# Eight-core hybrid decoder layer: start-up loads, first-tile order, dense groups and read-outs, and the weight fold moved between tiles

### Which function is being tuned?

```python
def hybrid_layer(h, rel_bias, norm_mix_g, w_in, pool_w, pool_scale, w_pool_br, sinks,
                 w_attn_br, w_out, norm_mlp_g, w_up, w_down):
    u = rms_norm(h, norm_mix_g)
    z = u @ w_in
    z_pool, z_q, z_k, z_v, z_gp, z_ga = jnp.split(z, [o1, o2, o3, o4, o5], axis=-1)
    pooled = multiscale_pool(z_pool)           # mean over 2/4/8/16 tokens, minus the token
    mixed = jnp.einsum("blgc,gcd->blgd", pooled, pool_w).reshape(B, L, POOL_WIDTH)
    y_pool = (mixed * pool_scale) @ w_pool_br
    y_attn = sliding_window_attention(q, k, v, sinks, rel_bias) @ w_attn_br
    merged = jax.nn.sigmoid(z_gp) * y_pool + jax.nn.sigmoid(z_ga) * y_attn
    h = h + merged @ w_out
    u2 = rms_norm(h, norm_mlp_g)
    h = h + jnp.square(jax.nn.relu(u2 @ w_up)) @ w_down
    return h
```

### Which lines change?

- Start: the scales are loaded ahead of x, and the four quarters of x are issued in two queues (SyncE and ScalarE). The halo load waits for the first piece of weights. The first weight piece is issued after the first quarter of x. TensorE starts its first z group chunk by chunk, and the halo groups stand behind the own ones.
- First tile: x of tile 1 is loaded after weight piece 6 and the tables after piece 9. GpSimd forms the squares of tile 1 ahead of issuing the last weight piece, which also waits for the tables. The mean squares of tile 1 and the exponentials of the tables come after gate group 8 instead of 11. Gate groups rotate through 8 banks instead of 5 (6 for the last tile).
- Slots: in slots 3 to 7 the order of z, q, k, v is changed; v groups 2 and 3 are read out by VectorE, through bank 0; VectorE reads out the `first` groups ahead of the product of the current scores and all `rest` groups ahead of the meta product. No pooling group stands in a slot any more.
- Fold: the 16 fold groups stand among the last 16 gate groups, one behind each, in banks 6 and 7; VectorE alone reads them out. The load of the folded weights, and behind it that of x for the residual, move behind the last store of gates.

```diff
--- before.py
+++ after.py
@@ -40,48 +40,37 @@
 SLOT = (((("z", 0), ("q", 0)), (("z", 1),)),
         ((("q", 1), ("z", 2)), (("q", 2),)),
         ((("z", 3), ("v", 0)), (("z", 4), ("r", 0))),
-        ((("z", 5), ("q", 3)), ()),
-        ((("z", 6), ("q", 4)), (("z", 7), ("v", 1))),
-        ((("k", 0), ("q", 5)), ()),
-        ((("k", 1), ("v", 2)), (("q", 6),)),
-        ((("v", 3), ("p", 0)), (("q", 7), ("p", 1), ("p", 2))))
+        ((("q", 3), ("z", 5)), ()),
+        ((("q", 4), ("z", 6)), (("v", 1), ("z", 7))),
+        ((("q", 5), ("k", 0)), ()),
+        ((("q", 6), ("v", 2)), (("k", 1),)),
+        ((("q", 7), ("v", 3)), ()))
...
-SLOT0 = (((("z", 0), ("q", 0)), (("z", 1),)),
-         ((("q", 1), ("z", 2)), (("q", 2),)),
-         ((("z", 3), ("v", 0)), (("z", 4),)),
-         ((("q", 3), ("z", 5)), ()),
-         ((("z", 6), ("q", 4)), (("z", 7), ("v", 1))),
-         ((("k", 0), ("q", 5)), (("r", 0),)),
-         ((("k", 1), ("v", 2)), (("q", 6),)),
-         ((("v", 3), ("p", 0)), (("q", 7), ("p", 1), ("p", 2))))
+SLOT0 = tuple((first, tuple(g for g in rest if g[0] != "r") + ((("r", 0),) if i == 5 else ()))
+              for i, (first, rest) in enumerate(SLOT))
 U_SLOT0 = {6: (0, 1, 2), 7: (3, 4, 5, 6, 7)}
-
-SLOT_C = tuple(((("c", 2 * i), ("q", i)),
-                (("z", i),) + more + (("c", 2 * i + 1),))
-               for i, more in enumerate(((), (), (), (("v", 0), ("k", 0)), (("v", 1), ("k", 1)), (("v", 2),), (("v", 3),), ())))
+SLOT_N = tuple((first, tuple(g for g in rest if g[0] != "r")) for first, rest in SLOT)
 
 _AYO = [("a", i) for i in range(8)] + [("y", i) for i in range(8)] + [("o", i) for i in range(8)]
 LAST = tuple(((_AYO[3 * i], _AYO[3 * i + 1]), (_AYO[3 * i + 2],)) for i in range(8))
-BANK = {(kind, j): 1 if kind in "qvr" else 0 for kind in "zqvkr" for j in range(8)}
-
-P_BANK = (0, 2, 3, 4, 0, 1, 2, 3)
-BANK.update({("p", c): P_BANK[c] for c in range(8)})
-BANK.update({("c", n): n % 2 for n in range(16)})
+BANK = {(kind, j): 1 if kind in "qr" or (kind == "v" and j < 2) else 0 for kind in "zqvkr" for j in range(8)}
+
+P_BANK = (2, 3, 4, 1, 0, 2, 3, 4)
...
 
 def slots_of(t):
-    return SLOT0 if t == 0 else LAST if t == NT - 1 else SLOT_C if t == NT - 2 else SLOT
...
-FIRST = (("r", 0), ("r", "h"),
-         ("z", 0), ("z", 2), ("z", 4), ("z", 6), ("z", "h0"), ("z", 1), ("z", 3), ("z", 5), ("z", 7), ("z", "h1"),
+    return SLOT0 if t == 0 else LAST if t == NT - 1 else SLOT_N if t == NT - 2 else SLOT
+
+
+
+FIRST = (("r", 0), ("z", 0), ("z", 2), ("z", 4), ("z", 6), ("z", 1), ("z", 3), ("r", "h"),
+         ("z", 5), ("z", 7), ("z", "h0"), ("z", "h1"),
          ("q", 0), ("q", 1), ("q", 2), ("q", 3), ("q", 4), ("q", 5), ("q", 6), ("q", 7),
          ("k", "h0"), ("k", "h1"), ("k", 0), ("k", 1), ("v", "h"), ("v", "m"), ("v", 0), ("v", 1), ("v", 2), ("v", 3))
 FIRST_BANK = {g: n % 6 for n, g in enumerate(FIRST)}
-Z_FIRST = (0, 2, 4, 6, "h0", 1, 3, 5, 7, "h1")
+Z_FIRST = (0, 2, 4, 6, 1, 3, 5, 7, "h0", "h1")
...
-        def pool_bank(t, c):
-            return P_BANK[c] if 0 < t < nt - 1 else (2, 3, 4, 0, 1, 2, 3, 4)[c]
+        def gate_bank(t, c):
+            return c % 8 if t < nt - 1 else c % 6
...
                     lhs = lambda kc: uTp[:, kc, 0:128]
                 else:
-                    e.wait_ge(v_uT, 8 * (j // 4 + 1) if t == 0 else uT_count(t))
+                    if t > 0 or j > 0:
+                        e.wait_ge(v_uT, 8 * (j // 4 + 1) if t == 0 else uT_count(t))
                     lhs = lambda kc: UTT[:, t % 2, kc, (j // 2) * 128:(j // 2 + 1) * 128]
                 take(bk)
-                group(bank(bk), 8, lhs, lambda kc: wz[:, half, kc, :], p_z)
+                for kc in range(8):
+                    if t == 0 and j == 0:
+                        e.wait_ge(v_uT, kc + 1)
+                    ins = e.matmul(bank(bk), lhsT=lhs(kc), rhs=wz[:, half, kc, :], start=(kc == 0), stop=(kc == 7))
+                ins.then_inc(p_z, 1)
...
-                freed[bk] = (a_v, 4 * t + b + 1)
+                freed[bk] = (a_v, 2 * t + b + 1) if b < 2 else (v_vb, 2 * t + b - 1)
 
             def pool_group(t, c):
-                bk = pool_bank(t, c)
+                bk = P_BANK[c]
...
-                bk = c % 5
+                bk = gate_bank(t, c)
...
-                e.wait_ge(a_v, 4 * (t + 1))
+                e.wait_ge(a_v, 2 * (t + 1))
+                e.wait_ge(v_vb, 2 * (t + 1))
...
-                freed[bk] = (v_cb, n // 2 + 1) if n % 2 == 0 else (a_cb, n // 2 + 1)
+                freed[bk] = (v_cb, n + 1)
...
 
             fb = FIRST_BANK
             mean_squares(0, fb["r", 0])
-            mean_squares(1, fb["r", "h"])
             e.wait_ge(d_w[0], 16)
-            for j in Z_FIRST[:5]:
+            for j in Z_FIRST[:4]:
                 z_group(0, j, fb["z", j])
             e.wait_ge(d_w[1], 16)
-            for j in Z_FIRST[5:]:
+            for j in Z_FIRST[4:]:
+                if j == 5:
+                    mean_squares(1, fb["r", "h"])
                 z_group(0, j, fb["z", j])
             for c in range(8):
                 if c % 2 == 0:
@@ -548,8 +544,8 @@
             for c in range(8):
                 pool_group(0, c)
             for c in range(16):
-                if c == 12:
-                    mean_squares(norm_no(1), 6)
+                if c == 9:
+                    mean_squares(norm_no(1), 7)
...
-                    elif kind == "p":
-                        pool_group(t + 1, j)
-                    elif kind == "c":
-                        cb_group(j, bk)
...
-                        if ("p", c) not in last_p:
-                            pool_group(t + 1, c)
+                        pool_group(t + 1, c)
                     values(t, 3)
                     for c in range(16):
                         gate_group(t + 1, c)
+                        if t + 1 == nt - 1:
+                            cb_group(c, 6 + c % 2)
...
-                e.activation(out=G[:, c, :], in_=bank(c % 5), func=AF.Sigmoid).then_inc(a_g, 1)
-
-            def fold(n, bk):
-
-                kc = n // 2
-                e.wait_ge(p_cb, n + 1)
-                if kc >= 2:
-                    e.wait_ge(d_cs[kc % 2], 16 * (kc // 2))
-                e.activation(out=cbs[kc % 2][:, 512:1024], in_=bank(bk), func=AF.Copy).then_inc(a_cb, 1)
+                e.activation(out=G[:, c, :], in_=bank(gate_bank(t, c)), func=AF.Sigmoid).then_inc(a_g, 1)
...
+            for q in (1, 3):
+                e.dma_start(out=xr[:, 2 * q:2 * q + 2, :], in_=xT_own[0, :, 2 * q:2 * q + 2, :]).then_inc(d_x[q], 16)
             e.wait_ge(g_set, 2)
...
-            for b in range(TB):
+            for b in range(2):
...
-                if c == 11:
-                    inv_rms(norm_no(1), bank(6), rsb)
+                if c == 8:
+                    inv_rms(norm_no(1), bank(7), rsb)
...
-                    elif kind == "c" and j % 2 == 1:
-                        fold(j, BANK[g])
                     elif kind == "r":
                         inv_rms(norm_no(t + 2), bank(BANK[g]), rsb)
-                    elif kind == "p" and j % 2 == 1:
-                        pooled(t + 1, j)
...
+            def v_copy(t, b, bk):
+                e.wait_ge(p_v, 2 + 4 * t + b + 1)
+                e.tensor_copy(out=Vr[:, kslot(1 + TB * t + b), :], in_=bank(bk)[:, 0:256]).then_inc(v_vb, 1)
...
+            e.wait_ge(a_rs, 2)
+            for half in range(2):
+                for k in range(8):
+                    n0 = 256 * half
+                    e.scalar_tensor_tensor(out=UTT[:, 0, k, n0:n0 + 256], in0=xr[:, k, n0:n0 + 256], scalar=scl[:, k:k + 1],
+                                           in1=rsb[:, n0:n0 + 256], op0=ALU.mult, op1=ALU.mult).then_inc(v_uT, 1)
+            for j in Z_FIRST[:4]:
+                z_copy(0, j, fb["z", j])
...
+            for j in Z_FIRST[4:6]:
+                z_copy(0, j, fb["z", j])
...
-            for j in Z_FIRST:
+            for j in Z_FIRST[6:]:
...
+            for b in range(2, TB):
+                v_copy(0, b, fb["v", b])
...
-            def fold(n, bk):
-
-                kc = n // 2
+            def fold(n):
+
+                kc, half = divmod(n, 2)
                 e.wait_ge(p_cb, n + 1)
-                if kc >= 2:
+                if kc >= 2 and half == 0:
                     e.wait_ge(d_cs[kc % 2], 16 * (kc // 2))
-                e.tensor_copy(out=cbs[kc % 2][:, 0:512], in_=bank(bk)).then_inc(v_cb, 1)
+                e.tensor_copy(out=cbs[kc % 2][:, half * 512:(half + 1) * 512], in_=bank(6 + n % 2)).then_inc(v_cb, 1)
...
                     mul_prev(t, i)
-                    mul_cur(t, i)
                     for g in first:
                         evict(g)
+                    mul_cur(t, i)
                     if i > 0 and i % 2 == 0:
                         attn_out(t, i // 2 - 1)
+                    for g in rest:
+                        evict(g)
                     if i % 2 == 0:
                         mul_meta(t, i // 2)
```

(73 more changed lines are left out.)

### What does the profiler show before the change?

The page is one execution under the profiler, slowest core; times in us unless marked ns, Lnnn a source line. Parts: engine busy times, 40 slices in busy tenths (PEclk is TensorE's granted clock), DMA queues, the critical chain, the costliest instruction groups (busy, mean ns, idle before and its releaser), DMA issues.

```text
span 1985.0 us, 27527 instructions; the slowest of 8 cores (1974.7 to 1985.0 us)
## 1 busy us (share of the span) xinstructions
PE 1902.8 (96%) x9946; PEld 860.3 (43%) x9946; DVE 598.1 (30%) x879; ACT 620.7 (31%) x1050; POOL 436.7 (22%) x416
## 2 busy tenths in 40 slices
PE   5899999999999899999999999999999999999998
PEld 2434444444443343444444444444444444444443
DVE  4153525234252426132142142132133123113202
ACT  2364545445454444220410410311311311221221
POOL 1443031230300000410600510420420330240240
PEclk9999999999999999999999999999999999999999
DMA  9927475483843193746736646656556555563451
GB/s 179 221 70 137 112 171 96 117 148 86 192 86 128 53 292 145 275 170 212 254 137 246 221 161 229 215 189 215 189 193 221 203 212 183 212 219 149 148 192 43
DMA packets 45698, 343.52 MB, mean 173 GB/s; under 512 B 4352, under 2 KB 4352, under 8 KB 25856
## 3 DMA queue, kind: packets, MB, share of 16 engines
q1 hardware_dynamic: 36480, 306.81, 44.5%
q0 software_dynamic: 9088, 34.95, 11.5%
HBM read 322.16 MB, written 75.50 MB: 200 GB/s over the span
## 4 chain that ended last, share of the span: by engine, by line
PE 86%; DMA 4%; ACT 4%; DVE 3%; issue 3%; POOL 0%; SPq 0%; ACTq 0%; DVEq 0%; POOLq 0%
PE ps L292 53%; PE ps L504 22%; PE ps L468 5%; DMA wA<-w_in 3%; PE ps L418 2%; PE ps L380 1%; DMA XZ<-xT_own 1%; ACT HID L673 1%; PE ps L409 1%; PE ps L478 1%; DVE XZ L837 1%; PE ps L352 1%; ACT HID L679 1%; ACT HID L687 1%; ACT HID L685 0%
## 5 line engine op out<-in xcount | busy, mean ns | idle before, releaser
L292 PE MATMUL ps<-UTT,wA 128*128 128x512 bf16 x3776 | 832.5, 380 | 14.6 <-DMA wA<-w_in 5.8
L292 PEld LDWEIGHTS ps<-UTT,wA 128*128 128x128 bf16 x3776 | 366.6, 98 | 466.5 <-issue 35.8
L1164 POOL TENSOR_TENSOR HID<-UTT 128x512 bf16<-128x512 f32 x256 | 280.8, 1101 | 951.6 <-ACT UTT L815 951.6
L504 PE MATMUL ps<-wA,HID 128*128 128x512 bf16 x2048 | 447.9, 379 | 0.0
L815 ACT ACTIVATE UTT<-ps 128x512 f32<-128x512 f32 x256 | 152.9, 597 | 638.8 <-PE ps L292 633.4
L504 PEld LDWEIGHTS ps<-wA,HID 128*128 128x128 bf16 x2048 | 199.2, 98 | 235.0
L292 PE MATMUL ps<-wA,UTT 128*128 128x512 bf16 (+1 forms) x768 | 155.0, 351 | 20.9 <-DVE XZ L837 8.4
L885 DVE TENSOR_TENSOR G<-ps,G 128x512 bf16<-128x512 f32 x56 | 38.7, 691 | 283.6 <-PE ps L292 283.6
L863 DVE TENSOR_TENSOR HID<-HID 128x1024 bf16<-128x1024 bf16 x62 | 44.9, 724 | 243.7 <-ACT HID L673 243.6
L468 PE MATMUL ps<-wA,QO 128*128 128x512 bf16 x512 | 113.8, 379 | 4.3 <-DVE QO L902 3.4
L697 ACT ACTIVATE G<-ps 128x512 bf16<-128x512 f32 x128 | 75.2, 597 | 129.2 <-PE ps L292 129.1
(11 more groups left out here) (108 smaller groups left out, 1202.3 us busy)
## 6 DMA issues: line engine op xcount, KB each, us to landing
wA<-w_up_bf SPq DMA_DIRECT2D x32, 2048.0 KB, 9.3
wA<-w_dn_bf SPq DMA_DIRECT2D x32, 2048.0 KB, 7.8
XZ<-xT_own SPq DMA_DIRECT2D x32, 512.0 KB, 7.7
gates_s<-G SPq DMA_DIRECT2D x16, 1024.0 KB, 12.6
XZ<-x_own SPq DMA_DIRECT2D x8, 2048.0 KB, 10.0
wA<-w_comb SPq DMA_DIRECT2D x8, 2048.0 KB, 15.4
wA<-w_out_bf SPq DMA_DIRECT2D x8, 2048.0 KB, 9.8
out<-XZ SPq DMA_DIRECT2D x32, 512.0 KB, 10.9
```

Of the source, the lines that this page charges most:

```text
L292: ins = e.matmul(out, lhsT=lhs(kc), rhs=rhs(kc), start=(kc == 0), stop=(kc == nk - 1))
L504: ins = e.matmul(bank(bk), lhsT=HID[:, kh * 16 + kc, b * 128:(b + 1) * 128], rhs=w[:, kc, :], start=(kh == 0 and kc == 0), stop=(kh == 1 a ...
L1164: e.tensor_tensor(out=HID[:, c, :], in0=rtmp[:, c % 4, :], in1=rtmp[:, c % 4, :], op=ALU.mult).then_inc(g_sq, 1)
```

### What were the times without the change?

| | |
|---|---|
| median of 3 runs | 1984.12 us (1983.16 to 2011.54) |
| profiled execution | 1986.61 us, span 1985.0 us on the slowest core |
| cores in the profile | 1974.7 to 1985.0 us, granted TensorE clock 0.994 to 0.999 |
| TensorE busy | 1902.8 us, 96% of the span |
| VectorE, ScalarE, GpSimd busy | 598.1, 620.7, 436.7 us |
| TensorE busy in 0-20, 20-40, 80-100, 100-120 us | 0.39, 15.38, 14.22, 17.05 us |
| TensorE busy in 240-340, 540-640, 640-740 us | 94.49, 92.85, 91.54 us |
| TensorE busy in 840-940, 940-1040 us | 99.70, 99.70 us |
| share of time of the DMA engines, 0-20, 20-40, 40-60, 60-80 us | 0.90, 1.04, 1.03, 0.98 |
| issue to landing (median): w_comb to SBUF, 2 MB, x8; w_dn, 2 MB, x32 | 15.4 us; 7.8 us |

### What was expected?

TensorE was taken to bound the kernel, with only 82.2 us without work to win: 1984 - 7 (tile 0) - 11 (slots) - 5 (fold) + 2 (read-back) = 1963, set to 1965 us for reappearing waits, range 1954 to 1976.

### What happened to the run time?

The edit hardly moved the run time (+0.48%).

The changed kernel took 1993.53 us (median of 5 runs, 1991.97 to 1995.79) against 1984.12 us: 1.0048 of the time before, with a 95% interval of 1.0032 to 1.0064. It is slightly slower, where 1965 us was forecast.

A forecast was written before the change was run, and what follows sets the result against it.

The forecast's parts named there:

- only idle time of TensorE can be won or lost: Whole kernel: TensorE is busy 1902.8 of 1985.0 us, no matmul goes, so only its 82.2 us without work can be won.
- a late read-back, late residual x: Last slots: read-back, residual x and output weights come late, 10 to 15 us of new waits, 1992 us; slower 0.01.
- Tile 0: Start and first tile: scales first, weight waits ended, tables' exponentials off the path to the first scores; 7 us won.
- the chain of squares: Start: VectorE waits until 12.38 us for the scales; with them first the chain ends 3 to 5 us sooner.
- the wait for weights: Tile 0: weight piece 10 no longer waits for the second x, ending the 5.78 us wait ahead of 90.63.
- Slots: Slots: read-outs go ahead of the product, winning 11 of 18.5 us of TensorE waits for z and v read-outs.
- Fold: Fold groups among the gates: the 5.5 us of waits for fold read-outs should go; 5 us won.
- Read-back: After the last gate: folded weights read back at about 729 us, wanted at 743.46; wait 0 to 4 us, 2 taken.
- the 2 us for reappearing waits: Whole kernel: some of the waits will reappear elsewhere, so the sum of 1963 us was set to 1965 us.

### Why was the prediction wrong?

**The main cause.** The change makes TensorE stop for 4.1 us at the pooling of tile 1, near 162 us. Its clock falls to half there on all eight cores, and in 11 of 17 executions one or two pairs of neighbouring cores, 5 to 8 us after the full clock has returned, fall to 0.81 of it for 159 to 162 us. The two cores lose some 28 us by that, and the time of the kernel is that of its slowest core. At 0.81 for 162.4 us, 162.4 x (1 - 0.81) = 31 us are lost if TensorE has work all the while. In the five executions of the result a pair fell every time. With the stop alone taken away, by forming five chunks of normalized x behind the pooling read-outs instead of ahead of them, no pair fell in 8 executions and the kernel took 1961.6 and 1962.4 us, 1.1% less than before the change. With a stop of 3.7 us put into the kernel before, pairs fell in 3 of 4 executions and it took 2007.9 us; without that stop a pair fell in 1 of 29.

**The step that failed: only idle time of TensorE can be won or lost.** The forecast took 1902.8 us of busy time as fixed and summed waits. That holds while the clock does. The waits that it listed against the change (a late read-back, late residual x) did not come; the one that came was of 4 us, which as a wait would have been small, and it changed the clock. Nothing in the forecast looked at which read-out stands behind which other work on VectorE once the pooling groups had left slot 7, although the order is in the diff: the read-out of the first pooling group now follows the five chunks of slot 7, 3.4 us. As a wait this term was worth 4.6 us; with the clock it was worth some 30.

**The stop, with the trace's own price, on a core that did not fall.** Tile 0's slots, pooling and gates, from the first meta scores of tile 0 to those of tile 1, take 85.94 us before and 88.77 us after on core 0; without the stop they take 84.21. So the stop costs 4.6 us by itself, 4.1 of idle time and the rest at half clock.

**Tile 0: 7 us were forecast, none came.** The forecast said that the chain of squares would end 3 to 5 us sooner and that the wait for weights would go. The chain ended 0.8 us sooner on core 0 (the mean squares at 18.80 instead of 19.61 us): with the scales ahead of x and x in two queues the first quarter of x lands at 10.2 instead of 5.7 us, so ScalarE begins later. Which of the two delays it was not tried. And the step left out a third queue, ScalarE's own program: the squares of the halo stand ahead of the inverse root that all z groups need, and the halo lands at 32.5 us. That cost 10 us of start. On core 0, the latest core before, they were won back because the wait for weights went and the gates ran through; over the eight cores the first meta scores came 2.7 us later on average (113.2 instead of 110.5 us). With the inverse root moved ahead, the first z group started at 21.7 us, 3.9 us sooner than before the change, but the first scores came only 2.5 us sooner than in the changed kernel as it is, for the last weight piece, held until the squares on GpSimd were done and the tables loaded, was 9.15 us late. With that hold gone too the first scores came at 96.6 to 99.5 us instead of 107.3 to 111.7. With the stop gone as well the first meta scores came at 102.6 us on average, 7.9 us sooner than before the change. So the 7 us were there, behind two waits by program order that the change itself brings.

**Slots: the right mechanism, a somewhat larger size.** 11 us were forecast of 18.5 us of waits for z and v read-outs. The five tiles from tile 1 on take 82.3 us each instead of 84.3 to 85.1 (core 0), 11.9 us in all, and the last tile's slots are 2.8 us shorter. Of the waits for z and v read-outs 0.4 us is left behind tile 0; 3.8 us of new waits for pooling read-outs stand against it.

**Fold: right.** 5 us were forecast. The tile before last goes from 102.16 to 91.57 us on core 0, 10.6 us, of which some 2.3 are what the new order gives every tile. On core 5, which waits longer for the two buffers of folded weights (two waits of 3.0 and 2.8 us, behind stores of up to 11 us), it goes from 102.3 to 99.2 us. Over the eight cores the tile is 6.7 us shorter on average, so the term is 4.4 us, and between 1 and 8 us on a single core.

**Read-back: 2 us were set against the change, 0 were due.** On core 0 the folded weights were asked for at 706.8 us and the y group at 720.8 us did not wait; on no core does a wait for them stand in the list.

**The sum, and luck in it.** The six cores that kept their clock are 18.1 us shorter on average than the same cores before: +1.9 us up to the first meta scores, +1.9 for the rest of tile 0 (the stop is in it), -11.5 for five tiles, -7.6 for the tile before last, -2.8 for the last tile and the second phase. (Core 0, the slowest before, won 24.5 us.) Executions without a fallen pair took 1965.6 to 1969.1 us, and the forecast was 1965. That agreement is in part luck: tile 0 cost 4 us where 7 were to be won, and the slots, the read-back and the 2 us for reappearing waits made up for it. The time was missed by 28.5 us, one fall.

**What stays open.** Why the stop brings a fall in one execution and not in the next, why in pairs and why one pair and not another, is not shown. A stop alone does not do it: with the inverse root moved ahead TensorE waits 7 to 12 us for weights at 90 to 100 us, all eight cores fall to half clock and come back to dense work, and no pair fell behind that wait in 7 executions. What differs at 162 us was not varied; one difference in the traces is the DMA engines, 1.04 and 0.97 busy in the two stretches of 10 us behind the later stop (core 0) and 0.40 and 0.19 behind the earlier one. In 3 of those 7 executions the stop at 162 us stood too, and no pair fell; if pairs fell at the rate of the changed kernel (11 of 17), the chance of that would be about 4 in 100. That TensorE has to run without a break up to the stop is not borne out: the kernel before has gaps of 1 to 4 us and half clock at 86 to 113 us on seven of eight cores in the profiled execution with a stop put in, and pairs fell in the three others. Whether the return of many cores at once matters was not tried, though the traces fit it: with the stop taken away one or two cores still fall to half near that point in each of four profiled executions, where with it all eight do. That the denser slots add to the risk is not shown either; they are not needed for it, and without the stop they do not bring it.

### What carries over to other kernels?

On eight cores a stop of TensorE of some 4 us can cost seven times its length, though a longer one elsewhere in the same kernel did not: look at the spans and granted clocks of all cores before explaining a median, and count executions, for the fall is not in each. When groups are moved between stages, write down for each engine that reads them out what now stands ahead of the read-out in its program: VectorE's chunks ahead of the pooling read-outs, ScalarE's halo squares ahead of the inverse root, and GpSimd's squares ahead of the last weight load each put a wait where a gain had been forecast. A load that is made later on purpose must have no consumer ahead of urgent work on an engine that works in program order.

### What did the runs show of the hardware?

The granted clock has a third level beside 1.2 and 2.4 GHz: 0.81 of full, for 162.4, 159.0 and 161.8 us in three profiled falls, equally long (within 0.1 us) on both cores of a pair. It began 4.6 to 8.1 us after the clock had come back from half.

```profile
180.00:320.00 140.00, 137.38 (x666) 56.09 (x680) 38.51 (x63) 59.62 (x85) 30.48 (x29) 0.81 0.50 110
```

That is core 6 of the changed kernel on the third chip, in the profiled execution with cores 6 and 7 fallen.

The Trainium skill, page "TensorE: Matmul & The Clock Gate", section "Seeing it yourself", describes a peak-current limiter that takes a whole die to 13/16 of the clock, 5 to 20 us after a third core of it starts dense matmuls, and holds it as long as the load lasts. The level (0.81 in the rows) and the onset, 5 to 8 us after the return to dense groups, agree with these traces. The rest does not: in the profiled falls a pair fell and not its die, the fall ended after 162 us under the same load, and the kernel before ran all eight cores 96% busy at a clock of 0.994 or more, with a fallen pair in 1 of 29 executions. The measurement decides: in the executions counted here the level came behind one certain stop of TensorE in 19 of 32 and without it in 1 of 45, with the same matmuls to do (three of these falls were profiled; the others are told by the mean clock and span of the pair).
